# Decoder layer on Trainium2: the sample tile's output, down, gate and embedding products and three norms with features on partitions

**Profiler page.** How to read it: one execution, slowest core, us unless ns; L and a number is a source line. 1 busy time by engine, 2 the same in 40 slices (tenths; PEclk the granted TensorE clock), 3 DMA queues, 4 the chain that set the end, 5 groups by cost and what they waited for, 6 DMA issues and landing times.

```text
span 976.3 us, 16426 instructions; the slowest of 8 cores (968.4 to 976.3 us)
## 1 busy us (share of the span) xinstructions
PE 907.1 (93%) x5513; PEld 464.6 (48%) x5513; DVE 449.0 (46%) x665; ACT 372.2 (38%) x613; POOL 180.2 (18%) x302
## 2 busy tenths in 40 slices
PE   3977799899899989998999999999999999999994
PEld 2433344544545454443475464645554444444442
DVE  3074547747672786579522121212113444444434
ACT  2355575486566554422321121111122333333332
POOL 6401501240140123222120000000011112112211
PEclk9897999899999999999899999999999999999998
DMA  9995107413525767953139952050530222122111
GB/s 185 158 197 121 60 7 204 170 51 89 160 88 87 207 216 204 186 147 104 44 46 167 168 86 43 2 86 1 87 99 11 82 92 82 57 92 92 52 51 55
DMA packets 72090, 100.88 MB, mean 103 GB/s; under 512 B 4411, under 2 KB 55227, under 8 KB 71993
## 3 DMA queue, kind: packets, MB, share of 16 engines
q1 hardware_dynamic: 42377, 70.43, 24.1%
q0 software_dynamic: 29632, 29.40, 20.8%
HBM read 101.87 MB, written 28.18 MB: 133 GB/s over the span
## 4 chain that ended last, share of the span: by engine, by line
PE 78%; DVE 8%; issue 5%; ACT 4%; DMA 2%; POOL 1%; DVEq 0%; SPq 0%; ACTq 0%; POOLq 0%
PE pg L807 30%; PE pg L1026 17%; PE pg L666 8%; PE pg L1046 6%; PE pg L782 5%; PE pg L664 4%; PE pg L698 2%; PE pg L1054 1%; ACT junk L1073 1%; ACT xtok L1073 1%; DVE L L1484 1%; DVE ctmp L1693 1%; DMA u<-uds 1%; PE pt L648 1%; DMA hst<-xp 1%
## 5 line engine op out<-in xcount | busy, mean ns | idle before, releaser
L807 PE MATMUL pg<-xn2T,slot 128*128 128x512 bf16 (+1 forms) x1600 | 291.6, 344 | 0.0
L807 PEld LDWEIGHTS pg<-xn2T,slot 128*128 128x128 bf16 x1600 | 156.1, 98 | 131.2 <-issue 7.3
L1026 PE MATMUL pg<-wdn,hid 128*128 128x512 bf16 (+1 forms) x748 | 166.5, 379 | 0.0
L1679 DVE TENSOR_TENSOR hid<-hid,pg 128x512 bf16<-128x512 bf16 (+1 forms) x110 | 65.2, 593 | 203.8 <-PE pg L807 199.3
L1073 ACT ACTIVATE hid<-pg 128x512 bf16<-128x512 f32 (+1 forms) x110 | 57.3, 522 | 236.1 <-PE pg L807 236.0
L1026 PEld LDWEIGHTS pg<-wdn,hid 128*128 128x128 bf16 (+1 forms) x748 | 73.0, 99 | 84.3 <-issue 0.4
L473 POOL TENSOR_SCALAR ss<-ss 128x1 f32<-128x1 f32 (+1 forms) x68 | 24.2, 356 | 415.5 <-ACT junk L1073 197.5
L1046 PE MATMUL pg<-wpgs,xn3T 128*128 128x512 bf16 (+1 forms) x272 | 65.6, 385 | 3.4 <-DVE xn3T L1822 3.4
L1815 DVE TENSOR_TENSOR hd<-hd,pg 128x512 f32<-128x512 f32 (+1 forms) x34 | 23.4, 687 | 87.1 <-PE pg L1026 87.1
L666 PE MATMUL pg<-xnT_odd,win 128*128 128x512 bf16 x256 | 58.1, 387 | 5.0 <-DVE lnB L1549 3.3
L666 PE MATMUL pg<-xnT_even,win 128*128 128x512 bf16 x256 | 59.3, 393 | 1.5 <-DVE xnT_even L1437 1.5
(11 more groups left out here) (225 smaller groups left out, 1113.3 us busy)
## 6 DMA issues: line engine op xcount, KB each, us to landing
u<-uds SPq DMA_DIRECT2D x64, 135.0 KB, 4.4
hst<-xp SPq DMA_DIRECT2D x16, 512.0 KB, 5.7
h1s<-hst SPq DMA_DIRECT2D x16, 512.0 KB, 5.1
hd<-h1s SPq DMA_DIRECT2D x16, 512.0 KB, 4.0
yp<-yb SPq DMA_DIRECT2D x16, 512.0 KB, 3.1
xst<-xp SPq DMA_DIRECT2D x13, 512.0 KB, 5.1
win<-w_in POOLq DMA_DIRECT2D x5, 1024.0 KB, 24.2
slot<-wg POOLq DMA_DIRECT2D x5, 1024.0 KB, 11.4
```

The costliest lines, as they stand in the source:

```text
L807: ins = e.matmul(bk[:, :cn], lhsT=w[:, k, 128 * n:128 * n + 128], rhs=xn2T[min(col, 3)][:, k, c0 - 512 * min(col, 3):c0 - 512 * min(col, 3 ...
L1026: ins = e.matmul(bk[:r, :], lhsT=hid[:, k, tok(i)], rhs=wd[:, k, 512 * half:512 * half + 512], start=(k == 0), stop=(k == 21))
L1679: e.tensor_tensor(out=h_, in0=h_, in1=B.at(("ff", k_, 1))[:, :cn], op=ALU.mult).then_inc(*N("hid", k_))
```

**Starting point.**

| what | value |
|---|---|
| time, median of 3 runs | 976.88 us (974.75 to 979.17) |
| profiled execution, its own time | 977.87 us |
| its span, slowest core (7) | 976.3 us; cores from 968.4 to 976.3 |
| mean granted TensorE clock, by core | 0.974 to 0.982 |
| TensorE matmul busy | 907.1 us, 93% of the span |
| VectorE, ScalarE, GpSimd busy | 449.0, 372.2, 180.2 us |
| the chain that ended last, by engine | TensorE 78%, VectorE 8%, issue 5%, ScalarE 4% |
| DMA | 100.88 MB, mean 103 GB/s |

**Reference program.**

```python
h = h + concat([o_a, o_b]) @ w_out                       # 1024 -> 1024
xn2 = rmsnorm(h, norm_ffn)
h = h + (silu(xn2 @ w_ffn_gate) * (xn2 @ w_ffn_up)) @ w_ffn_down   # 1024 -> 2816 -> 1024
gate = sigmoid(rmsnorm(h, norm_ple) @ w_ple_gate)        # 1024 -> 1024
h = h + gate * (p_l @ w_ple_proj)                        # 256 -> 1024
y = rmsnorm(h, norm_final)
# rmsnorm(h, g) = h * rsqrt(mean(h*h, axis=-1) + 1e-6) * g
# done for the prompt (2048 tokens a core) and for the sample (64 tokens a core)
```

**Modification.** Tile 16 is kept with features on partitions through the last part: a block of 128 partitions by 8 x 64, feature 128k + p at partition p, token t at column 64k + t. The host hands in the sample's input so (`xsT`), takes its output so (`ys`), and the intermediate store is so too (`h1sT`). In the output, down, gate and embedding products the weights become the stationary operand (128 x 128) and the 64 tokens move. The three norms of tile 16 no longer turn the tile: ScalarE squares, TensorE sums over partitions with float32 matmuls against a column of ones, VectorE takes the mean, GpSimd the power and a diagonal matrix, TensorE spreads it over all partitions by a float32 matmul, and VectorE scales. The down product of tile 16 is one piece and stands after tile 14's transposes and ahead of tile 15's; tile 14's gate product is split around the sum.

```diff
+        def h16(i):
+            return hst[:, i % 3, 0:512]
         def out_proj(i):
+            if i == 16:
+                bk = bank(("out", i, 0), "h1", i, 1)
...
+                for n in range(8):
+                    for k in range(8):
+                        ins = e.matmul(bk[:, TS * n:TS * n + TS], lhsT=wout[:, n // 4, k, 128 * (n % 4):128 * (n % 4) + 128], rhs=catS[:, k, :], start=(k == 0), stop=(k == 7))
+        def sum_S(n):
+            bk = bank(("st16", n), "ms16", n)
+            e.wait_ge(*W("sq16", n))
+            for k in range(8):
+                ins = e.matmul(bk[:TS, 0:1], lhsT=squares_S(n)[:, TS * k:TS * k + TS], rhs=ones_f[:, 0:1], start=(k == 0), stop=(k == 7))
...
+        def spread_S(n):
+            bk = bank(("rb16", n), "n16", n)
+            e.wait_ge(*W("dg16", n))
+            e.matmul(bk[:, 0:TS], lhsT=ones_f[:TS, :], rhs=dgS[:], start=True, stop=True).then_inc(*N("rb16", n))
...
             elif k_ == 25:
                 out_proj(16)
+            elif k_ == 26:
+                sum_S(1)
             elif k_ == 27:
-                transposes(16, "x2T", "xn2T")
+                spread_S(1)
...
+        def down_S():
+            bk = bank(("dn", 16, 0), "h2", 16, 1)
+            e.wait_ge(*W("hid", NU - 1))
+            for n in range(8):
+                for k in range(22):
+                    ins = e.matmul(bk[:, TS * n:TS * n + TS], lhsT=wd[:, k, 128 * n:128 * n + 128], rhs=hid[:, k, tok(16)], start=(k == 0), stop=(k == 21))
...
+        def gates_S():
+            bk = bank(("pg", 16, 0), "sig", 16, 1)
+            e.wait_ge(*W("xn3T", 16))
+            for n in range(8):
                 for k in range(8):
+                    ins = e.matmul(bk[:, TS * n:TS * n + TS], lhsT=wpg[:, n // 4, k, 128 * (n % 4):128 * (n % 4) + 128], rhs=xn3T[:, 0, k, :TS], start=(k == 0), stop=(k == 7))
...
+            for n in range(8):
                 for k in range(2):
+                    ins = e.matmul(bk[:, TS * n:TS * n + TS], lhsT=wpp[:, k, 128 * n:128 * n + 128], rhs=pT[:, 0, k, :TS], start=(k == 0), stop=(k == 1))
...
-        for i in range(NT):
+        for i in range(16):
             down(i, 0)
             if i >= 2:
                 gates(i - 2)
             down(i, 1)
             if i:
                 turn3(i - 1)
+        down_S()
+        turn3(15)
+        gate_half(14, 0)
+        sum_S(2)
+        gate_half(14, 1)
+        spread_S(2)
         gates(15)
-        turn3(16)
-        gates(16)
+        gates_S()
+        sum_S(3)
+        spread_S(3)
...
# GpSimd
+        def rs_S(n):
+            e.wait_ge(*W("ms16", n))
+            e.tensor_tensor(out=ss[:TS, n, 16:17], in0=ss[:TS, n, 16:17], in1=mhalf[:TS, 0:1], op=ALU.pow).then_inc(*N("rs16", n))
...
+            e.tensor_scalar(out=dgS[:], in0=ident_f[:TS, :TS], scalar1=ss[:TS, n, 16:17], scalar2=None, op0=ALU.mult, op1=ALU.bypass).then_inc(*N("dg16", n))
...
# ScalarE, last stage
-        for i in range(1, NT):
+        for i in range(1, 16):
             h2_norm(i)
+            if i == 15:
+                sq_S(2)
             gate(i - 1)
             h3_square(i - 1)
-        gate(16)
-        h3_square(16)
+        gate(15)
+        h3_square(15)
...
+        a(yb[:, 1, 0:512], B.at(("pg", 16, 0))[:], AF.Sigmoid).then_inc(*N("sig", 16, 1))
+        sq_S(3)
...
# VectorE, last stage: h_ is the tile's 128 x 512 block
+        e.tensor_tensor(out=h_, in0=h_, in1=B.at(("dn", 16, 0))[:], op=ALU.add).then_inc(*N("h2", 16, 1))
+        x3_turned(15)
+        gated(14, (0,))
+        mean_S(2)
...
+        gain_S(2)
+        gated(14, (1,))
...
+        scaled_S(2, xn3T[:, 0, :, :TS]).then_inc(*N("xn3T", 16))
...
+        h3(14)
+        out_y(14)
         gated(15)
-        x3_turned(16)
         h3(15)
...
+        e.tensor_tensor(out=yb[:, 1, 0:512], in0=yb[:, 1, 0:512], in1=B.at(("pp", 16, 0))[:], op=ALU.mult).then_inc(*N("prod", 16, 1))
...
+        e.tensor_tensor(out=h_, in0=h_, in1=yb[:, 1, 0:512], op=ALU.add).then_inc(*N("h3", 16))
         out_y(15)
-        gated(16)
-        h3(16)
-        out_y(16)
+        mean_S(3)
+        gain_S(3)
...
+        scaled_S(3, per_feature(yb[:, 1, 0:512])).then_inc(*N("y", 16))
```

More of the change, by code:

```diff
@@ L41 @@
 SAMPLE_SIGNALS = dict(
-    pe=("inS_ps", "ktS_ps", "scS_ps", "hist_ps", "st_ps", "oS_ps", "Sn_ps", "soS_ps", "lnS_ps"),
-    act=("fS", "qS", "ogS", "cgS", "lfS", "E1S", "E2S", "ktS", "S0b", "sqoS", "sqzS", "msqS", "rso_ln", "rso_S", "rs_ln_ln", "rs_lnS", "z_actS"),
-    dve=("cstS", "vS", "ufs_new", "bS", "qdS", "nkS", "Yout", "scmS", "ufs", "scp_sb", "scs_sb", "vm", "Sn", "oS",
+    pe=("inS_ps", "ktS_ps", "scS_ps", "hist_ps", "st_ps", "oS_ps", "Sn_ps", "soS_ps", "lnS_ps", "st16", "rb16"),
+    act=("fS", "qS", "ogS", "cgS", "lfS", "E1S", "E2S", "ktS", "S0b", "sqoS", "sqzS", "msqS", "rso_ln", "rso_S", "rs_ln_ln", "rs_lnS", "z_actS", "sq16"),
+    dve=("ms16", "gn16", "n16", "cstS", "vS", "ufs_new", "bS", "qdS", "nkS", "Yout", "scmS", "ufs", "scp_sb", "scs_sb", "vm", "Sn", "oS",
          "ctmp", "zS_sum", "zS", "zbS", "sso_S", "var0S", "varS", "muS", "mrS", "z_rsS", "z_lnS", "o_rsS", "catS"),
-    pool=("Sn_scaled",))
+    pool=("Sn_scaled", "rs16", "dg16"))
 SEMAPHORE = {name: "samples_" + engine for engine, names in SAMPLE_SIGNALS.items() for name in names}
@@ L126, in dout @@
         return nc.dram_tensor(name, shape, F32, kind="ExternalOutput").ap()
-    xp = din("xp", [2048, D]); xs = din("xs", [TS, D])
+    xp = din("xp", [2048, D]); xs = din("xs", [TS, D]); xsT = din("xsT", [128, 8 * TS])
     pp = din("pp", [16, 128, 256]); ps_ = din("ps", [128, 2 * TS])
@@ L137, in build_once @@
     nfin = din("nfin", [1, D])
-    yp = dout("yp", [2048, D]); ys = dout("ys", [TS, D])
+    yp = dout("yp", [2048, D]); ys = dout("ys", [128, 8 * TS])
     shp = dout("shp", [4, 128, 128]); scp = dout("scp", [30, 512])
@@ L141, in build_once @@
     h1s = nc.dram_tensor("h1s", [NTOK, D], F32, kind="Internal").ap()
+    h1sT = nc.dram_tensor("h1sT", [128, 8 * TS], F32, kind="Internal").ap()
     uds = nc.dram_tensor("uds", [4, 128, 544], BF16, kind="Internal").ap()
@@ L155, in build_once @@
     xtok = at("xtok", 78848, [128, 2, D], BF16)
+    sqx = at("sqx", 78848, [128, 2, 512], F32)
     tS = at("tS", 82944, [128, 4, TS], F32)
@@ L225, in build_once @@
     xn3 = [at("xn3_0", 40960, [128, D], BF16), at("xn3_1", 111616, [128, D], BF16)]
+    sqh = at("sqh", 40960, [128, 512], F32)
     xn3T = at("xn3T", 43008, [128, 2, 8, 128], BF16)
@@ L248, in build_once @@
     vec = const_at("vec", [128, 64], F32)
+    ones_f = const_at("ones_f", [128, 128], F32)
+    dgS = const_at("dgS", [64, 64], F32)
     cw = const_at("cw", [128, 4, 31], F32)
@@ L284, in xnT_of, with per_feature, squares_S, gained_S @@
         return xnT_odd if g % 2 else xnT_even
+    def h16(i):
+        return hst[:, i % 3, 0:512]
+    def per_feature(ap):
+        return ap.rearrange("p (k t) -> p k t", t=TS)
+    def squares_S(n):
+        return {1: sqx[:, XTOK_AT[("x2T", 16)] % 2, :], 2: sqh[:], 3: yb[:, 1, 512:1024]}[n]
+    def gained_S(n):
+        return {1: z[:, 0, :], 2: yb[:, 1, 512:1024], 3: hd[0][:, 0:512]}[n]
     def per_head(ap):
@@ L299, in load_h @@
                 e.wait_ge(*W("xn2", i - 3))
-            e.dma_start(out=hst[:rows(i), i % 3, :], in_=xs if i == 16 else xp[tok(i), :]).then_inc(*Dm("h_in%d" % (i % 3), i))
+            e.dma_start(out=h16(i) if i == 16 else hst[:, i % 3, :], in_=xsT if i == 16 else xp[tok(i), :]).then_inc(*Dm("h_in%d" % (i % 3), i))
         def store_h(i):
             e.wait_ge(*W("h1", i, 1))
-            e.dma_start(out=h1s[tok(i), :], in_=hst[:rows(i), i % 3, :]).then_inc(*Dm("h1_out%d" % (i % 3), i))
+            e.dma_start(out=h1sT if i == 16 else h1s[tok(i), :], in_=h16(i) if i == 16 else hst[:, i % 3, :]).then_inc(*Dm("h1_out%d" % (i % 3), i))
         def store_x2(g, half):
@@ L436, in load_hd @@
                 e.wait_ge(*W("y", i - 4))
-            e.dma_start(out=hd[i % 4][:rows(i), :], in_=h1s[tok(i), :]).then_inc(*Dm("hd_in%d" % (i % 4), i))
+            e.dma_start(out=hd[i % 4][:, 0:512] if i == 16 else hd[i % 4][:], in_=h1sT if i == 16 else h1s[tok(i), :]).then_inc(*Dm("hd_in%d" % (i % 4), i))
         for i in range(4):
@@ L442, in sync @@
             e.wait_ge(*W("y", i))
-            e.dma_start(out=ys if i == 16 else yp[tok(i), :], in_=yb[:rows(i), i % 3, :]).then_inc(*Dm("y_out%d" % (i % 3), i))
+            e.dma_start(out=ys if i == 16 else yp[tok(i), :], in_=yb[:, i % 3, 0:512] if i == 16 else yb[:, i % 3, :]).then_inc(*Dm("y_out%d" % (i % 3), i))
             if i + 4 < NT:
@@ L493, in pool @@
         const(e.memset(ones_b[:], 1.0))
+        const(e.memset(ones_f[:], 1.0))
         const(e.memset(cmask[:], -1.0))
@@ L514, in pair @@
                 e.dma_start(out=slot_of(j, which)[:], in_=ksrc(w, 512 * j, 128 * PAIR_N[j])).then_inc(*Dm("w_slot%d" % (2 * (j % 2) + which), j))
+        def rs_S(n):
+            e.wait_ge(*W("ms16", n))
```

(193 more changed lines are left out.)

**Effect.** The edit saved 0.84% of the run time.

| what | before | after |
|---|---|---|
| time, median (runs) | 978.26 us (6) | 970.39 us (6) |
| ratio, 95% interval | | 0.9916 [0.9891, 0.9940] |
| span of the slowest core | 976.3 us | 965.0 us |
| TensorE matmul busy on that core | 907.1 us | 897.9 us |

The kernel became 0.8% faster, about 8 us by these runs. One of the six runs of each kernel was slow (over 1100 us, at a lower clock) and is left out of the ratio. Against those the gain is 6.2 us, but the kernel after was not run beside them, so the two sets are not strictly comparable.

What follows compares the result with a forecast made beforehand. It took TensorE time (busy 93% of the span) plus the serial chain after its last products as the bound. Savings of 1.7 us and about 7 us, 8.7 us off 976.9, gave 968.2 us, between 964.5 and 972.8.

Steps and rivals of the forecast that it cites:

- The last stage: From the sample's down product to the last store: shorter products and waits gone, store issued about 7 us earlier.
- The rate of the small matmuls: Sample's products: each matmul of 64 columns takes 33 ns, from 32 in 1.19 us and 64 in 2.12 us.
- The output product: Sample's output product: 2.1 us instead of 3.6, wait and transposes go, norm adds 1.4 us; about 1.7 us saved.
- TensorE done some 10 us earlier: At the end: TensorE finishes some 10 us earlier, but VectorE, ScalarE and a longer norm keep part from the end.
- the forecast's store near 966 us: At the end: the last store is issued near 966 instead of 973.1, about 7 us.
- two waits for a turned tile: Last stage: waits for xn3T of tile 15 (1.6 us) and of the sample (1.8 us) go.
- Slower by the weight load: Small matmuls cost 98 ns, not 33; three products take 31 us instead of 19; about 983 us; slower 0.02.
- the old products at 19 us in sum: In the slower case: the three products take 31 us instead of 19.

Runs made afterwards that it cites:

- the 21 runs of before: 21 other runs of the unchanged kernel before, beside which the experiments stand; median 976.57 us.

**Why the prediction held, and which of its steps missed.**

The last stage is here the time from tile 14's last transposes to the issue of the last store.

**Main cause.** The change takes time from TensorE where nothing covers it, above all in the sample's down product: 176 matmuls of 64 moving columns take 5.3 us, where 44 matmuls of 512 columns with a half-filled stationary side took 9.9 us (4.93 and 4.94). With these 176 issued twice, the last stage grew from 31.0 to 36.1 us, no shorter than before the change (35.9 us on five cores, 34.5 us on three), and the kernel took 974.86 us against 976.57 us before the change. Outside that stage stand the 1.5 us of the output product and 0.8 us of a shorter last store. The other savings of the stage, the new order and the shorter gate and embedding products, are together about paid for by the longer last norm. The layout also fills 128 partitions instead of 64 on VectorE and ScalarE, so that the last residual sum takes 0.69 us instead of 1.22 us; no run separates this from the rest.

**The rate of the small matmuls: right, a little cautious.** The forecast was 33 ns each. The down product needed 5.13 us for 176, 29 ns each. The Trainium skill, TensorE: Matmul & The Clock Gate, Back-to-back issue gap, gives an isolated gap of N / 2.4 + 2.5 ns at full clock, by which 64 columns take an estimated 29.2 ns. The same section of the Trainium skill says that in a stream with a weight load for each matmul this formula counts too little at small N; here, with a new 128x128 weight load for each one, it fits.

**The output product: right.** 1.7 us were forecast and 1.52 us came, and the 444.05 us between it and the last stage did not change, so nothing of it was lost on the way.

**The last stage: mechanism right, size missed.** 7 us were forecast. It went from 35.9 to 31.0 us, 4.9 us less, on the five cores where the clock fell during the old gate product, and 3.5 us less on the three where it did not (34.5 us before). The forecast had TensorE done some 10 us earlier, and it was, by 10.9 us. It also said that not all of it would reach the end, since VectorE and ScalarE still had two tiles in order and a longer norm followed, and both held: the sample's last residual sum came 8.0 us earlier, 24.2 us behind tile 14's transposes, and the norm behind it gave 3.0 us back. What was mis-sized is that norm. With transposes at 937.2 us in the trace of before, such a sum would end at 961.4 us, so the forecast's store near 966 us leaves the norm an estimated 4.6 us; it took 6.77 us. The forecast did not write down where it put the sum, so this split goes by the measured one. The steps of the norm are a square of 0.63 us, the float32 sum of squares 1.84 us, the mean 0.15 us, the power on GpSimd 0.91 us where the old one took 0.54 us, the diagonal 0.44 us, the spreading 0.66 us, the scaling 0.69 us, and a hand-over between engines at most of them. The old norm took 3.73 us from the residual sum to the store; as the last norm it fed no matmul and turned no tile, so here the new layout had no transposes to save.

**The clock: missed.** The forecast named no loss of clock behind its own saving. But a TensorE that finishes early waits longer: it idled 6.65 us, the granted clock fell to 0.50 (1.2 GHz), and the sum took 1.84 us instead of the 1.09 us of the same sum in the second norm. With the idle time filled by 28 unused matmuls the stage took 29.95 us instead of 30.97 us, so the clock gave back 1.0 us, half of the 2.2 us by which the norm was mis-sized. The Trainium skill, TensorE: Matmul & The Clock Gate, What's actually happening, says that the throttled state is the default and activity releases it; the granted 0.50 there and 1.00 in the filled kernel agree.

**Order against layout: both, mostly the layout.** With the new order in the old layout the last stage took 33.15 us and the kernel 975.05 us. With the new layout and the down product back behind tile 14's gate product (output product included) the stage took 32.01 us and the kernel 971.95 us. With both, 30.97 us and 970.39 us. The forecast named two waits for a turned tile (1.6 and 1.8 us) as gone with the new order; on top of the layout, removing them was worth 1.04 us, since the residual sum came 1.8 us earlier and the fallen clock took 0.8 us back.

**Why the total still fitted.** The sum of the parts is 1.5 us for the output product, 3.5 to 4.9 us for the last stage and 0.8 us for the store, which landed 2.0 instead of 2.9 us after its issue and which the forecast did not name: 5.8 to 7.2 us, not 8.7. Against the 21 runs of before, the measured difference is 6.2 us. The 8 us of the first comparison are likely to hold more than the change; the interval [0.9891, 0.9940] allows from 6 to 11 us. In the profiled executions the slowest cores differ by 11.3 us, and 4.0 us of that lie ahead of the output product: the sample's output product began at 484.1 us before and at 480.1 us after. In three other kernels with the same program up to there as the kernel after, the latest core began at 482.4, 483.9 and 484.5 us. So those 4 us look like a spread of the early part and no effect of the change, and that the total came so near the forecast is in part luck. The cause of the spread was not looked into.

**Slower by the weight load: did not come.** Had each small matmul cost its load's 98 ns, the down product would have taken 17 us; it took 5.3 us. The forecast put the old products at 19 us in sum; by its own rows (3.64, 9.86 and 6.2 us) they are 19.7 us, which changes nothing here.

**What to carry to other kernels.**

In this kernel a tile with few rows was better off on the moving side: its product then cost its own columns, here 64 at 29 ns per 128x128 block, and not a full 512 columns with half the array empty. Before counting a TensorE saving, follow the chain behind the last product: here the last norm took 3.0 us more, because with features on partitions it needs a sum and a spreading on TensorE (2.5 us together) and the hand-overs to them, and no other work covers them. A TensorE made faster just ahead of a serial tail waits longer there, and its next piece may run at the lower clock. And look at the store as well: the same 256 KB from 128 partitions instead of 64 landed 0.9 us sooner. The host now turns the sample's input and output, which the device time does not count.

**What was new about the hardware.**

A float32 matmul with a 128x64 stationary operand and one moving column shows as two instructions: eight took 16 instructions and 1.09 us at full clock, 1.84 us at half. Their weight loads took nearly as long (1.01 us of loads for 1.09 us of matmuls), which suggests that the loads set it and not the one column; no run changed either.

The power on GpSimd took 0.91 us with 64 rows in this norm, 0.54 us in the old one, while VectorE was at work beside it with a 128x512 float32 product. Another small pass on GpSimd did the same in the kernel before, core 7: 0.92 us where VectorE had a 128x1024 pass under way (953.90 to 955.17), and 0.18 us where VectorE had none.

```profile
954.30 0.92 POOL L473 TENSOR_SCALAR ss<-ss 64x1 f32<-64x1 f32 x1 [2.38 <-ACT xn L1073]
...
970.78 0.18 POOL L473 TENSOR_SCALAR ss<-ss 64x1 f32<-64x1 f32 x1 [6.77 <-ACT ybj L1073]
```

No run took the VectorE pass away, so that it is the cause is not shown.

TensorE kept its full clock over an idle time of 3.21 us in the kernel with the layout alone, and came out of 6.65 us at 0.50 in the kernel after. The idle time just before is not all that counts: with the layout alone the spreading, 2.13 us of idle behind that sum, ran at 0.50 and took 0.66 us, while on seven cores of the filled kernel it took 0.40 us behind the same 2.13 us.
